# Expert products with tokens held and weights streamed, the context products behind each unit

### Which function is being tuned?

```python
D_MODEL, SEQ, DEC_SEQ = 1024, 128, 1024        # context and latent tokens
N_EXPERTS, EC_CAPACITY_FACTOR, EXPERT_FF = 16, 2, 1024

def expert_choice_ffn(h, w_router, w_gate, w_up, w_down):
    b, l, d = h.shape
    t = b * l
    cap = EC_CAPACITY_FACTOR * t // N_EXPERTS   # 128 latent rows, 16 context rows of each expert
    hf = h.reshape(t, d)
    aff = jax.nn.softmax((hf @ w_router).astype(jnp.float32), axis=-1)
    vals, idx = lax.top_k(aff.T, cap)
    xs = hf[idx]
    hid = jax.nn.silu(jnp.einsum('ecd,edf->ecf', xs, w_gate)) * jnp.einsum('ecd,edf->ecf', xs, w_up)
    out = jnp.einsum('ecf,efd->ecd', hid, w_down) * vals[..., None].astype(h.dtype)
    y = jnp.zeros_like(hf).at[idx.reshape(-1)].add(out.reshape(-1, d))
    return y.reshape(b, l, d)
```

### What was edited?

The roles of weights and tokens are swapped in the experts. The tokens' rows are held by TensorE and the weights stream past, 512 columns to a matmul for the latent rows. The latent products are now made of three float32r products; ScalarE makes the high part of each weight unit (`high`), VectorE its low part (`low`). The 16 context rows of an expert are multiplied in plain float32 by the raw weights: they are held as 128x32 blocks, one in each of four groups of 32 columns of the array, and each group streams its own 256 weight columns. A unit of weights is now 256 rows of a matrix, with all 1024 columns, and each unit's context products stand right behind its latent ones. The result comes out untransposed, so the 16 transposes of it at the end of an expert go, while the hidden rows are turned ahead of the down units (8 transposes and 2 for the context). The gathers, the scaled output and the adding of it to memory stay, with the context rows laid out in quarters.

```diff
-        wq = [at(f"wq{j}", j * 2 * SL, [P, KD, 2 * P]) for j in range(12)]
-        xg_l = at("xg_l", Z, [P, D])
...
+        raw = [at(f"raw{j}", j * 2 * SL, [P, 2, D]) for j in range(12)]
+        e_hi = [at(f"e_hi{j}", Z + j * 2 * SL, [P, 2, D], F32R) for j in range(4)]
+        e_lo = [at(f"e_lo{j}", Z + (8 + 2 * j) * SL, [P, 2, D], F32R) for j in range(4)]
...
-            def load_unit(e, j, first):
-                w3 = (w_gate, w_up)[j % 2] if j < 8 else w_down
-                q = j // 2 if j < 8 else j - 8
+            def load_unit(e, u, first):
+                w3 = (w_gate, w_up, w_down)[u // 4]
                 if not first:
-                    sp.wait_ge(unit_made, 12 * e - 12 + j + 1)
-                sp.dma_start(wq[j][:], w3[0][bass.ds(e, 1), :, q * 2 * P:(q + 1) * 2 * P]
-                             .rearrange("a (k p) n -> p (a k) n", p=P)).then_inc(wq_in[j], 16)
+                    sp.wait_ge(raw_used, 12 * e - 12 + u + 1)
+                if not first or u >= 6:
+                    sp.wait_ge(raw_in[u % 6], 16 * (2 * e + u // 6))
+                sp.dma_start(raw[(u + 8) % 12][:], w3[0][bass.ds(e, 1), (u % 4) * 2 * P:(u % 4 + 1) * 2 * P, :]
...
             def turn_rows(e):
                 pe.wait_ge(got_l, 16 * (e + 1))
-                pe.wait_ge(got_c, 16 * (e + 1))
+                for half in range(2):
+                    for k in range(4 * half, 4 * half + 4):
+                        tr = pe.transpose(ps[:, 2 + half, (k % 4) * P:(k % 4 + 1) * P], xg_l[:, k * P:(k + 1) * P], ident)
+                    tr.then_inc(xg_turned, 1)
+            def turn_context(e):
                 for k in range(KD):
-                    pe.transpose(ps[:, 4 + k // 4, (k % 4) * P:(k % 4 + 1) * P], xg_l[:, k * P:(k + 1) * P], ident)
-                for k in range(KD):
-                    tr = pe.transpose(ps[:, 6, k * CAP_C:(k + 1) * CAP_C], xg_c[:, k * P:(k + 1) * P], id16)
-                tr.then_inc(xg_turned, 1)
-            def unit(e, j, src):
-                pe.wait_ge(wq_in[j], 16 * (e + 1))
+                    tr = pe.transpose(ps[:, 4, CAP_Q + k * CAP_C:CAP_Q + (k + 1) * CAP_C], xg_c[:, k * P:(k + 1) * P], id16)
+                tr.then_inc(ctx_turned, 1)
+            def latent(e, u, bank0, x_h, x_l):
+                pe.wait_ge(e_lo_done, 12 * e + u + 1)
+                for kk in range(2):
+                    k = 2 * (u % 4) + kk
+                    first, last = k == 0, k == KD - 1
+                    wh, wl = e_hi[u % 4][:, kk, :], e_lo[u % 4][:, kk, :]
+                    for n in range(2):
+                        pe.matmul(ps[:, bank0 + n, :], x_h[:, k, :], wh[:, n * 512:n * 512 + 512], start=first, stop=False)
+                    for n in range(2):
+                        pe.matmul(ps[:, bank0 + n, :], x_h[:, k, :], wl[:, n * 512:n * 512 + 512], start=False, stop=False)
+                    for n in range(2):
+                        mm = pe.matmul(ps[:, bank0 + n, :], x_l[:, k, :], wh[:, n * 512:n * 512 + 512], start=False, stop=last)
+                mm.then_inc(lat_used, 1)
+            def context(u, bank, col, held):
+                for kk in range(2):
+                    k = 2 * (u % 4) + kk
+                    for j in range(4):
+                        mm = pe.matmul(ps[32 * j:32 * j + 32, bank, col:col + CAP_Q], held(k),
+                                       raw[(u + 8) % 12][:, kk, j * CAP_Q:(j + 1) * CAP_Q], start=(k == 0), stop=(k == KD - 1))
+                mm.then_inc(raw_used, 1)
+            def rows_c(k):
+                return xc[:, k, :]
+            def hidden_c(k):
+                return hcT[:, k % 2, 32 * (k // 2):32 * (k // 2) + 32]
+            def expert(e, last):
+                pe.wait_ge(ctx_copied, e + 1)
+                for u in range(4):
+                    if u % 2 == 0:
+                        pe.wait_ge(x_hi_done, 2 * e + u // 2 + 1)
+                        pe.wait_ge(x_lo_done, 2 * e + u // 2 + 1)
+                    latent(e, u, 0, x_hi, x_lo)
+                    context(u, 4, 0, rows_c)
+                pe.wait_ge(out_ready, 2 * e)
+                for u in range(4, 8):
+                    latent(e, u, 2, x_hi, x_lo)
+                    context(u, 7, CAP_Q, rows_c)
+                for half in range(2):
+                    pe.wait_ge(hid_done, 3 * e + half + 1)
+                    for k in range(4 * half, 4 * half + 4):
+                        tr = pe.transpose(ps[:, half, (k % 4) * P:(k % 4 + 1) * P], hid[:, k * P:(k + 1) * P], ident)
+                    tr.then_inc(hid_turned, 1)
+                if not last:
+                    turn_rows(e + 1)
+                pe.wait_ge(hid_done, 3 * e + 3)
+                if not last:
+                    pe.wait_ge(got_c, 16 * (e + 2))
                 for m in range(2):
-                    for k in range(KD):
-                        mm = pe.matmul(ps[:, j % 4, m * CAP:(m + 1) * CAP], wq[j][:, k, m * P:(m + 1) * P], src[:, k, :],
-                                       start=(k == 0), stop=(k == KD - 1))
-                mm.then_inc(unit_made, 1)
-            def expert(e, last):
-                pe.wait_ge(xT_ready, 2 * e + 2)
-                for j in range(8):
-                    if j < 4:
-                        pe.wait_ge(unit_act, 8 * e)
-                    elif j % 2:
-                        pe.wait_ge(unit_dve, 4 * e + (j - 3) // 2)
-                    else:
-                        pe.wait_ge(unit_act, 8 * e + (j - 2) // 2)
-                    unit(e, j, xT)
+                    tr = pe.transpose(ps[:, 4, m * P:(m + 1) * P], hid_c[:, m * P:(m + 1) * P], ident)
                 if not last:
-                    pe.wait_ge(out_ready, 2 * e)
-                    turn_rows(e + 1)
-                pe.wait_ge(unit_act, 8 * e + 4)
-                pe.wait_ge(unit_dve, 4 * e + 4)
-                for j in range(8, 12):
-                    unit(e, j, hid)
-                pe.wait_ge(unit_act, 8 * e + 8)
-                if not last:
-                    pe.wait_ge(xT_ready, 2 * e + 4)
+                    turn_context(e + 1)
                 else:
-                    pe.wait_ge(out_ready, 2 * e)
-                for k in range(KD):
-                    pe.transpose(ps[:, 4 + k // 4, (k % 4) * P:(k % 4 + 1) * P], outT[:, k, 0:CAP_L], ident)
-                for k in range(KD):
-                    tr = pe.transpose(ps[0:CAP_C, 6 + k // 4, (k % 4) * P:(k % 4 + 1) * P], outT[:, k, CAP_L:CAP], ident)
-                tr.then_inc(out_turned, 1)
+                    tr.then_inc(ctx_turned, 1)
+                for u in range(8, 12):
+                    if u % 2 == 0:
+                        pe.wait_ge(hT_hi_done, 2 * e + (u - 8) // 2 + 1)
+                        pe.wait_ge(hT_lo_done, 2 * e + (u - 8) // 2 + 1)
+                    latent(e, u, 5, hT_hi, hT_lo)
+                    if u == 8:
+                        pe.wait_ge(ctx_copied, e + 2)
+                    context(u, 7, 0, hidden_c)
...
+            def high(e, u):
+                act.wait_ge(raw_in[u % 6], 16 * (2 * e + u // 6 + 1))
+                if not isinstance(e, int) or 12 * e + u >= 4:
+                    act.wait_ge(lat_used, 12 * e + u - 3)
+                act.copy(e_hi[u % 4][:].rearrange("p k n -> p (k n)"), raw[(u + 8) % 12][:].rearrange("p k n -> p (k n)"))\
+                   .then_inc(e_hi_done, 1)
+            def high_rows(e):
+                for half in range(2):
+                    act.wait_ge(xg_turned, 2 * e + half + 1)
+                    act.copy(x_hi[:, 4 * half:4 * half + 4, :].rearrange("p k n -> p (k n)"), ps[:, 2 + half, :]).then_inc(x_hi_done, 1)
...
             def expert(e, last):
-                for q in range(4):
-                    act.wait_ge(unit_made, 12 * e + 2 * q + 1)
-                    act.wait_ge(unit_dve, 4 * e + q)
-                    act.activation(sg[:], unit_of(2 * q), ACT.Silu).then_inc(unit_act, 1)
+                for u in range(4, 8):
+                    high(e, u)
+                act.wait_ge(lat_used, 12 * e + 4)
+                act.wait_ge(hid_turned, 2 * e)
+                for half in range(2):
+                    act.activation(hid[:, half * 512:half * 512 + 512], ps[:, half, :], ACT.Silu).then_inc(sg_done, 1)
+                act.wait_ge(raw_used, 12 * e + 4)
+                act.wait_ge(hid_done, 3 * e)
+                act.activation(sg_c[:], ps[:, 4, 0:CAP_Q], ACT.Silu).then_inc(sg_done, 1)
+                for u in range(8, 12):
+                    high(e, u)
+                for half in range(2):
+                    act.wait_ge(hid_turned, 2 * e + half + 1)
+                    act.copy(hT_hi[:, 4 * half:4 * half + 4, :].rearrange("p k n -> p (k n)"), ps[:, half, :]).then_inc(hT_hi_done, 1)
+                copy_context(e, e + 2, not last, True)
                 if not last:
-                    rows_to_xT(e + 1)
-                act.wait_ge(out_turned, e)
-                for q in range(4):
```

(226 more changed lines are left out.)

6 lines of the change are left out of this document (removed).

### What does the profiler show before the change?

One profiled execution on the slowest core, in us unless ns is written; L12 is line 12 of the kernel. 1 busy time (PEld: TensorE's weight loads), 2 busy tenths in 40 slices (PEclk: granted clock), 3 DMA queues, 4 the chain that ended last, 5 costly groups with the idle time before them and its releaser, 6 DMA issues.

```text
span 2281.6 us, 34248 instructions
## 1 busy us (share of the span) xinstructions
PE 2103.1 (92%) x13741; PEld 1979.8 (87%) x13741; DVE 723.9 (32%) x1368; ACT 382.0 (17%) x672; POOL 186.1 (8%) x232
## 2 busy tenths in 40 slices
PE   5699999999999999999998972999999999999992
PEld 1488888888999999999997862999999999999991
DVE  1755545565553323232124546000000010000004
ACT  4422222221111121111112320000010000000002
POOL 1001101010000000000000220000000001000003
PEclk9899999999999999999999985999999999999996
DMA  8102111214453111113228465788888888888854
GB/s 273 49 18 71 38 41 37 76 46 141 141 146 107 37 46 37 46 37 100 85 88 278 162 221 200 248 274 277 276 263 264 272 262 255 274 277 277 273 186 176
DMA packets 327702, 363.69 MB, mean 159 GB/s; under 512 B 10372, under 2 KB 293964, under 8 KB 327652
## 3 DMA queue, kind: packets, MB, share of 16 engines
q1 hardware_dynamic: 312960, 311.17, 42.9%
q0 software_dynamic: 14592, 51.83, 7.4%
q10 hardware_dynamic: 100, 0.03, 0.0%
HBM read 321.14 MB, written 41.84 MB: 159 GB/s over the span
## 4 chain that ended last, share of the span: by engine, by line
PE 88%; DVE 5%; DMA 2%; issue 2%; ACT 1%; POOL 0%; ACTq 0%; SPq 0%; DVEq 0%; POOLq 0%
PE ps L1027 33%; PE ps L770 10%; PE ps L771 10%; PE ps L772 10%; PE ps L792 3%; PE ps L793 3%; PE ps L794 3%; PE ps L841 2%; PE ps L842 1%; PE ps L951 1%; PE ps L843 1%; PE ps L953 1%; PE ps L952 1%; DMA xa<-in_x_sample_dram 1%; PE ps L1055 1%
## 5 line engine op out<-in xcount | busy, mean ns | idle before, releaser
L1027 PE MATMUL ps<-xT,wq 128*128 128x144 f32 x4096 | 506.3, 287 | 1.3 <-ACT xT L1353 1.3
L1027 PEld LDWEIGHTS ps<-xT,wq 128*128 128x128 f32 x4096 | 504.5, 191 | 1.7 <-ACT xT L1353 1.4
L770 PE MATMUL ps<-h_hi,w_hi 128*128 128x384 f32 x960 | 321.8, 335 | 2.2 <-DVE w_lo L1455 2.2
L771 PE MATMUL ps<-h_lo,w_hi 128*128 128x384 f32 x960 | 320.7, 334 | 0.0
L772 PE MATMUL ps<-h_hi,w_lo 128*128 128x384 f32 x960 | 320.7, 334 | 0.0
L1027 PE MATMUL ps<-hid,wq 128*128 128x144 f32 x2048 | 255.1, 287 | 0.7 <-issue 0.7
L1027 PEld LDWEIGHTS ps<-hid,wq 128*128 128x128 f32 x2048 | 251.7, 190 | 1.3 <-issue 0.9
L770 PEld LDWEIGHTS ps<-h_hi,w_hi 128*128 128x128 f32 x960 | 180.3, 188 | 9.2 <-issue 5.2
L771 PEld LDWEIGHTS ps<-h_lo,w_hi 128*128 128x128 f32 x960 | 180.3, 188 | 0.0
L772 PEld LDWEIGHTS ps<-h_hi,w_lo 128*128 128x128 f32 x960 | 180.2, 188 | 0.0
L1914 DVE TENSOR_TENSOR hid<-ps,sg 128x288 f32<-128x288 f32 x64 | 29.3, 458 | 450.6 <-PE ps L1027 450.6
(11 more groups left out here) (241 smaller groups left out, 2474.2 us busy)
## 6 DMA issues: line engine op xcount, KB each, us to landing
wq<-in_w_down_dram SPq DMA_DIRECT2D x64, 1024.0 KB, 5.0
wq<-in_w_gate_dram SPq DMA_DIRECT2D x64, 1024.0 KB, 7.3
wq<-in_w_up_dram SPq DMA_DIRECT2D x64, 1024.0 KB, 7.3
w_raw<-in_w_in_dram SPq DMA_DIRECT2D x48, 512.0 KB, 4.0
ada_k<-in_w_ada_dram SPq DMA_DIRECT2D x64, 256.0 KB, 2.8
merged_d<-merged POOLq DMA_DIRECT2D x16, 576.0 KB, 3.5
ada<-in_w_ada_dram SPq DMA_DIRECT2D x4, 2048.0 KB, 14.3
ret_part<-merged_d POOLq DMA_DIRECT2D x8, 576.0 KB, 4.1
```

The lines of the kernel that those rows point to most:

```text
L770: pe.matmul(out, w_hi[:, slot, k, :], xh, start=(k == 0), stop=False)
L771: pe.matmul(out, w_hi[:, slot, k, :], xl, start=False, stop=False)
L1027: mm = pe.matmul(ps[:, j % 4, m * CAP:(m + 1) * CAP], wq[j][:, k, m * P:(m + 1) * P], src[:, k, :], start=(k == 0), stop=(k == KD - 1))
```

### What were the times without the change?

| | before |
|---|---|
| median of 3 runs | 2285.93 us (2282.83 to 2286.24) |
| profiled execution, its own time | 2283.23 us |
| its span in the profile | 2281.6 us |
| mean granted TensorE clock | 0.966 |
| TensorE matmul busy | 2103.1 us (92%) |
| VectorE busy | 723.9 us (32%) |
| ScalarE busy | 382.0 us (17%) |
| DMA, mean over the span | 159 GB/s |

### What was predicted before the run?

TensorE was taken to bound the expert stage; the terms sum to 46.4 us an expert, 4.8 less, 77 us over 16 experts, with 3 us given back for splitting the first rows. Predicted 2205 us, range 2140 to 2300.

### What happened to the run time?

The kernel needs nearly the same time, 0.19% less.

| | before | after |
|---|---|---|
| median | 2284.85 us (20 runs) | 2280.75 us (20 runs) |
| span of the profiled execution | 2281.6 us | 2279.0 us |
| TensorE matmul busy | 2103.1 us | 2111.8 us |
| VectorE busy | 723.9 us | 1183.5 us |
| ScalarE busy | 382.0 us | 736.8 us |

The ratio is 0.9981, with a 95% interval of 0.9974 to 0.9988: 4.1 us less, or 0.18%. The time lies inside the range forecast, 2140 to 2300 us, near its upper end.

A forecast was written before the change was run, and what follows sets the result against it.

The forecast's parts named there:

- Latent products: Expert stage, TensorE: 144 float32r matmuls of 512 columns at 0.227 us each, 32.7 us an expert, replacing 384 float32 ones.
- Context products, streaming: Expert stage: 96 float32 matmuls of 256 columns, 0.218 us each, four column groups side by side: 24 rounds, 5.2 us.
- Going in and out of the narrow shape: Around the context rounds: an estimated 0.16 us a round in case the pipeline runs empty, 3.9 us an expert.
- Transposes and hand-over: Per expert: 26 remaining transposes at an estimated 0.1 us, 2.6 us; TensorE's wait from up to down some 2 us.
- The splits: VectorE's splits in the experts: 2.4 us a unit, 29 us an expert, about 35 with its other work, under the bound.
- The loads: DMA in the experts: 13.8 MB an expert would take 41.5 us at 332 GB/s, under the bound, though close.
- The start: Ahead of the experts: splitting the first rows gives 3 us of the gain back.
- The strongest way to the other side: Column groups run one behind another: context 20.9 us instead of 9.1, an expert 58, kernel about 2400 us; chance called real.

### Why the prediction missed: the context products cost what the latent ones gained

The cause of the measured outcome: the swap made the latent products of an expert with their transposes and waits 10.7 us cheaper, and made the 16 context rows, which had ridden along with the latent ones, 10.2 us dearer. They now take 14.4 us, 10.3 of it streaming and 4.1 the way in and out of another array shape; as riders they had taken 4.2.

| us of one expert | before | after | change |
|---|---|---|---|
| context rows | 4.2 | 14.4 | +10.2 |
| all the rest | 47.07 | 36.4 | -10.7 |
| an expert | 51.23 | 50.76 | -0.47 |

The 4.2 was measured by streaming only the 128 latent columns in the kernel before (an expert fell from 51.23 to 47.07 us). The 14.4 is 12 units of 1.20 us, read from the timeline of the kernel after, and it is made of 48 rounds of streaming (four passes abreast, 0.215 us), 10.3 us, and 12 times the way from the latent products with their 128x128 blocks to the context products with their narrow 128x32 blocks and back, about 0.34 us each, 4.1 us. Both parts were measured by themselves: with each context product made twice, 16 passes more took 0.86 us more; with the context products in 3 blocks of an expert and not 12, a block of 64 passes took 3.78 us, 0.34 more than its 16 rounds, and the kernel 2224.6 us, 56 less than the kernel after.

Point by point, the sum of the prediction (46.4 us an expert) against the trace (50.76):

- Latent products, 144 float32r matmuls of 512 columns: 32.7 us forecast, 33.5 measured (96 at 0.233, 48 down ones at 0.231). Before, they were 384 passes of 0.1117 us, 42.9 us. The pace read from the mixer nearly carried over.
- Context products, streaming: 24 rounds of 0.218 us, 5.2 us, forecast; 48 rounds of 0.215, 10.3 us, measured. **This is the step that failed.** The prediction scaled 0.1225 us of 144 columns to 0.218 us of 256. That pace was read from the count in the chain of waits (x256), which counts the profile's records, and was applied to matmuls counted in the code. A float32 matmul of this kernel leaves two records (passes). The pace itself was right. It would have shown in the page before: the code has 2048 matmuls for the gate and up units, and the row says x4096. The 32 and 384 matmuls that are told of a unit and an expert of the kernel before are such passes too; the code has 16 and 192. For the float32r matmuls code and trace agree, which is why that term came out right.
- Going in and out of the narrow shape: 3.9 us forecast, 4.1 measured. The total came out right by luck: 0.16 us was charged to each of 24 rounds, where it is 0.34 us for each of 12 stretches, and no more between the rounds within one: 16 rounds in one stretch leave the same 0.34.
- Transposes and hand-over: 4.6 us forecast (2.6 and 2), 2.86 measured. The transposes were sized about right; the 2 us of waiting at the hand-over from up to down are hardly there. With the context products left out, TensorE did stand idle for 2.1 us there, waiting for VectorE's product, so the context products cover this wait.
- The splits stayed under the bound as forecast: 2.29 us a unit on VectorE (2.4 forecast), 33.0 us busy an expert (35 forecast), and in the page TensorE waits for no weight split in the experts. The loads too, at 0.81 of the DMA engines' time.
- The start: 3 us lost forecast. The experts' first product starts at 1420.50 us against 1415.84, 4.7 later. The splitting of the first rows was expected to cost it; the chain of waits of the kernel after shows mostly something else, two weight splits that VectorE makes ahead of a step (`halves`) of the choice of rows:

```profile
1403.26 0.15 DVE sel_f L1982
1403.42 4.40 DVE e_lo L1962 x2
1407.82 0.17 DVE halves L1988
```

The terms that missed are 0.8 + 5.1 + 0.2 - 1.7 = 4.4 us an expert, 70 us for 16, and the start adds 2. The forecast was 76 us too low. It also had a slip of its own: 2285.93 less 77 and plus 3 is 2212 us, and 2205 was put down, 7 us that no term carries. The three make 79; the last 3 us are not accounted for.

The strongest way to the other side that was named, column groups running one behind another, is not what happened: with all context products put through one group the 16 passes of a unit took 3.64 us and not 1.07, and the kernel 2769.7 us. Had that rival been priced with passes too, 192 of them at 0.218 us, it would have come to some 2730 us, near that time, and not to 2400. The Trainium skill (TensorEngine Tiling (Array Packing), Key Properties) says that tiles can run in parallel and that a change of tiling mode drains the engine. The trace agrees with the first: 1.07 us over four groups against 3.64 in one. With the second it is in keeping: some 0.34 us at the edges of each stretch, with "issue" before the weight loads on either side. How much of that is a drain is not shown, since the type of the products changes at the same edges. The Trainium skill (FP8 and Floating Point Precision, TensorE Precision Notes) says that true float32 takes four passes through the array. The trace shows two records for each matmul, and a record costs 0.85 ns a column over 144 columns where a float32r matmul costs 0.44 over 512; by time that is nearly four to one.

Not settled: why the latent matmuls of the gate and up units start 0.233 us apart and those of the mixer 0.227, 0.6 us of an expert. With the context products in three blocks the down ones came to 0.227 too, and the gate and up ones stayed at 0.233. Not settled either: what part of the 0.34 us belongs to the shape and what to the type; no run changed one alone.

### What carries over to other kernels?

Before a pace from one row is applied to instructions counted in the code, compare the row's count with the code's: a float32 matmul leaves two records here, a float32r one only one. When a few extra columns ride along in a streamed operand, price what they cost when they lose their ride (4.2 us an expert became 14.4), since it can eat the whole gain of the main product. Products of another array shape and type are better kept together: a stretch of them cost 0.34 us here beside its streaming, and gathering the 12 stretches of an expert into 3 was worth 56 us of 2281. Before a product is priced as a gain, ask what wait it covers: with the context products left out, an expert lost 14.4 us of work and only 10.6 of time.

### What did the runs show of the hardware?

- Four matmuls that hold 32 columns each, in four column groups, start within 0.05 us of one another and stream abreast, also in plain float32: a round of four passes takes 0.215 us for 256 columns, and with all of them in one group a single pass takes 0.214.
- Taking work off TensorE let its granted clock fall: without the context products it was 0.94 over 1500 to 1900 us, and 1.00 with them. In that run TensorE stood idle for some 2.1 us at each hand-over. Behind one of them, over 1692.0 to 1695.5 us, the granted clock was 0.50 (1.2 GHz) and float32r pairs took 0.85 us; over 1696.6 to 1700.0 it was 1.00 (2.4 GHz) and they took 0.47:

```profile
1687.64 1.25 PE ps L1098 x8
1688.89 1.44 PE ps L1049 x8
1690.76 0.96 PE ps L1054 x8
1691.72 1.15 PE ps L1065 x2
1692.87 0.85 PE ps L1067 x2
...
1696.62 0.47 PE ps L1065 x2
```
